# Input projections, rotations and the conformer norm of a two-layer decoder step: PSUM pieces of 352 columns in place of 512, 512 and 32

## What was changed

Every matmul of `product` and of `norm_var` now writes one of three pieces of 352 columns, each in a PSUM bank of its own, and every reader of these banks takes them through a view of three pieces. The number of matmuls, the contraction tiles, the jobs and the semaphores stay the same. Where an output is laid out with a history and by sample (`XBC`, `CC`), the last piece holds 320 columns of the prompt and the 32 of the samples, so the copy takes three instructions in place of two; the feed-forward stage's copy is moved into the same helper as it was. The V projections and the transposes (`turn`) don't change. The diff in full:

```diff
--- before.py
+++ after.py
@@ -48,7 +48,6 @@
 QUARTERS = 4
 QKEYS = PAST_LEN // QUARTERS
 THIRD = TOK // 3
-COLS = [(0, 512), (512, 512), (SEQ, NS)]
 
 
 T_KI, T_QI, T_XBC, T_GATE, T_GLU, T_Z, T_K, T_Q, T_V = 0, 1, 3, 9, 11, 13, 17, 19, 21
@@ -776,9 +775,9 @@
 
                 if n >= 2:
                     await_freed(pe, n - 2)
-                for first, w in COLS:
+                for third in range(3):
                     for k in range(k_tiles):
-                        mm = pe.matmul(job_psum(n, w, first=first), stationary(k), moving(k)[:, first:first + w],
+                        mm = pe.matmul(thirds(n)[:, third, :], stationary(k), third_of(moving(k), third),
                                        start=k == 0, stop=k == k_tiles - 1)
                 mm.then_inc(full[n % 2], 1)
 
@@ -856,9 +855,9 @@
                 squares = norm_tmp(name)[0]
                 for k in range(tiles):
                     pe.wait_ge(ln_sq, k + 1)
-                    for first, w in COLS:
-                        mm = pe.matmul(job_psum(n, w, first=first), norm_width(name)[:, :],
-                                       squares[k % 2][:, first:first + w], start=k == 0, stop=k == tiles - 1)
+                    for third in range(3):
+                        mm = pe.matmul(thirds(n)[:, third, :], norm_width(name)[:, :],
+                                       third_of(squares[k % 2], third), start=k == 0, stop=k == tiles - 1)
                     mm.then_inc(full[n % 2] if k == tiles - 1 else ln_used, 1)
 
             pe.wait_ge(set_up, 1)
@@ -1364,6 +1363,12 @@
             def copy(dst, src):
                 return act.activation(dst, src, ACT.Copy)
 
+            def copy_projected(dst, history, first_sample, seg_len, ps):
+
+                copy(dst[:, history:history + 2 * THIRD].rearrange("p (a b) -> p a b", a=2), ps[:, 0:2, :])
+                copy(dst[:, history + 2 * THIRD:first_sample], ps[:, 2, 0:SEQ - 2 * THIRD])
+                return copy(samples(dst[:, first_sample:], seg_len, history, DEC_SEQ), by_sample(ps[:, 2, SEQ - 2 * THIRD:]))
+
             def high_part(m):
 
                 name = SPLIT[m]
@@ -1430,7 +1435,7 @@
                 rstd = norm_tmp(name)[1]
                 await_full(act, n)
                 act.wait_ge(saved, 8)
-                act.activation(rstd, job_psum(n), ACT.Sqrt, bias=EPSC[:, :]).then_inc(free[n % 2], 1)
+                act.activation(in_thirds(rstd), thirds(n), ACT.Sqrt, bias=EPSC[:, :]).then_inc(free[n % 2], 1)
                 for k in range(tiles):
                     act.wait_ge(ln_mul, k + 1)
                     act.activation(dst[:, k, :], norm_src(name, k), func, bias=params[:, bcol + k:bcol + k + 1],
@@ -1475,21 +1480,16 @@
                     await_full(act, n)
                     if T_XBC <= j < T_GATE:
                         t = j - T_XBC
-                        copy(XBC[:, t, SSD_H:SSD_S0], job_psum(n, SEQ))
-                        copy(samples(XBC[:, t, SSD_S0:], SSD_SEG, SSD_H, DEC_SEQ),
-                             by_sample(job_psum(n, NS, first=SEQ))).then_inc(f, 1)
+                        copy_projected(XBC[:, t, :], SSD_H, SSD_S0, SSD_SEG, thirds(n)).then_inc(f, 1)
                     elif j in (T_GATE, T_GATE + 1):
                         act.wait_ge(hist_set, 1)
-                        act.activation(MIX[:, 6 + j - T_GATE, :], job_psum(n), ACT.Sigmoid).then_inc(f, 1)
+                        act.activation(in_thirds(MIX[:, 6 + j - T_GATE, :]), thirds(n), ACT.Sigmoid).then_inc(f, 1)
                     elif T_Z <= j < T_K:
-                        act.activation(MIX[:, j - T_Z, :], job_psum(n), ACT.Silu).then_inc(f, 1)
+                        act.activation(in_thirds(MIX[:, j - T_Z, :]), thirds(n), ACT.Silu).then_inc(f, 1)
                     else:
                         dst = (T0 if j == T_KI else QI[:, j - T_QI, :] if j < T_XBC
                                else KTL[:, j - T_K, :] if j < T_Q else QT[:, j - T_Q, :])
-                        if n < 2:
-                            copy(in_thirds(dst), thirds(n)).then_inc(f, 1)
-                        else:
-                            copy(dst, job_psum(n)).then_inc(f, 1)
+                        copy(in_thirds(dst), thirds(n)).then_inc(f, 1)
                     if j == T_QI:
 
                         r = slice(DT_ROW, DT_ROW + SSD_HEADS)
@@ -1693,11 +1693,7 @@
                     if name[0] == "up":
                         await_full(act, n)
                         act.wait_ge(u_hist, i + 1)
-                        u, ps = U[:, i % 2, :], thirds(n)
-                        copy(u[:, FFN_H:FFN_H + 2 * THIRD].rearrange("p (a b) -> p a b", a=2), ps[:, 0:2, :])
-                        copy(u[:, FFN_H + 2 * THIRD:FFN_S0], ps[:, 2, 0:SEQ - 2 * THIRD])
-                        copy(samples(u[:, FFN_S0:], FFN_SEG, FFN_H, DEC_SEQ), by_sample(ps[:, 2, SEQ - 2 * THIRD:])
-                             ).then_inc(free[n % 2], 1)
+                        copy_projected(U[:, i % 2, :], FFN_H, FFN_S0, FFN_SEG, thirds(n)).then_inc(free[n % 2], 1)
                         if i % 2:
                             silu_gate(i // 2)
                     if m + 2 < len(SPLIT):
@@ -1717,7 +1713,7 @@
                 await_full(dve, n)
                 for k in range(tiles):
                     s = norm_src(name, k)
-                    dve.tensor_tensor(s, s, job_psum(n), ALU.subtract).then_inc(
+                    dve.tensor_tensor(in_thirds(s), in_thirds(s), thirds(n), ALU.subtract).then_inc(
                         free[n % 2] if k == tiles - 1 else ln_ready, 1)
 
             def norm(name):
@@ -1802,7 +1798,7 @@
                     await_full(dve, n)
                     step.then_wait(dve.scalar_tensor_tensor(out=raw, in0=raw, scalar=scale, in1=c("cos"),
                                                             op0=ALU.mult, op1=ALU.mult))
-                    step.then_wait(dve.scalar_tensor_tensor(out=ROPE, in0=job_psum(n), scalar=scale, in1=c("sin"),
+                    step.then_wait(dve.scalar_tensor_tensor(out=in_thirds(ROPE), in0=thirds(n), scalar=scale, in1=in_thirds(c("sin")),
                                                             op0=ALU.mult, op1=ALU.mult))
                     dve.tensor_tensor(raw, raw, ROPE, ALU.add).then_inc(free[n % 2], 1)
 
@@ -1812,7 +1808,7 @@
                         await_freed(dve, n - 1)
                     step.then_wait(dve.tensor_tensor(T0, raw, c("cos"), ALU.mult))
                     await_full(dve, n)
-                    step.then_wait(dve.tensor_tensor(ROPE1, job_psum(n), c("sin"), ALU.mult))
+                    step.then_wait(dve.tensor_tensor(in_thirds(ROPE1), thirds(n), in_thirds(c("sin")), ALU.mult))
                     dve.tensor_tensor(raw, T0, ROPE1, ALU.add).then_inc(free[n % 2], 1)
 
                 aside, inline = [], []
@@ -1872,10 +1868,10 @@
                     elif name[0] == "dup":
                         dve.wait_ge(angles_loaded, 16)
                         await_full(dve, n)
-                        dve.tensor_tensor(KID, job_psum(n), c("cos"), ALU.mult).then_inc(free[n % 2], 1)
+                        dve.tensor_tensor(in_thirds(KID), thirds(n), in_thirds(c("cos")), ALU.mult).then_inc(free[n % 2], 1)
                     elif name[0] == "rotdup":
                         await_full(dve, n)
-                        dve.tensor_tensor(ROPE1, job_psum(n), c("sin"), ALU.mult).then_inc(free[n % 2], 1)
+                        dve.tensor_tensor(in_thirds(ROPE1), thirds(n), in_thirds(c("sin")), ALU.mult).then_inc(free[n % 2], 1)
                         await_freed(dve, n)
                         await_freed(dve, JOB[("dup",)])
                         step.then_wait(dve.tensor_tensor(KID, KID, ROPE1, ALU.add))
@@ -1909,9 +1905,13 @@
                         if t == 0:
                             dve.wait_ge(hist_set, 1)
                         await_freed(dve, JOB[("in", T_GATE + t)])
-                        dve.tensor_tensor(CC[:, t, CC_H:CC_S0], job_psum(n, SEQ), MIX[:, 6 + t, 0:SEQ], ALU.mult)
+                        two = slice(0, 2 * THIRD)
+                        dve.tensor_tensor(CC[:, t, CC_H:CC_H + 2 * THIRD].rearrange("p (a b) -> p a b", a=2), thirds(n)[:, 0:2, :],
+                                          MIX[:, 6 + t, two].rearrange("p (a b) -> p a b", a=2), ALU.mult)
+                        dve.tensor_tensor(CC[:, t, CC_H + 2 * THIRD:CC_S0], thirds(n)[:, 2, 0:SEQ - 2 * THIRD],
+                                          MIX[:, 6 + t, 2 * THIRD:SEQ], ALU.mult)
                         dve.tensor_tensor(samples(CC[:, t, CC_S0:], CC_SEG, CC_H, DEC_SEQ),
-                                          by_sample(job_psum(n, NS, first=SEQ)), by_sample(MIX[:, 6 + t, SEQ:TOK]),
+                                          by_sample(thirds(n)[:, 2, SEQ - 2 * THIRD:]), by_sample(MIX[:, 6 + t, SEQ:TOK]),
                                           ALU.mult).then_inc(free[n % 2], 1)
                         if t == 0:
```

## The program it belongs to

```python
SEQ, DEC_BATCH, DEC_SEQ, D_MODEL, DEPTH = 1024, 8, 4, 1024, 2

def trunk_layer(x, params, l, pos, ...):
    u = x @ params['w_in'][l]
    z, xbc, dt_raw, q, k, v, qi, ki, wi, glu = jnp.split(u, points, axis=-1)
    xbc, ssd_conv_new = causal_dwconv(xbc, ssd_conv_prev, ...)      # 4 taps, then silu and the SSD scan
    ...
    q, k = rope(q, pos), rope(k, pos)
    qi, ki = rope(qi, pos), rope(ki, pos)
    y_att = attend(q, k, v, qi, ki, wi)                              # 256 best keys per query by the indexer's scores
    gl = glu[..., :CC_WIDTH] * jax.nn.sigmoid(glu[..., CC_WIDTH:])
    c, cc_conv_new = causal_dwconv(gl, cc_conv_prev, ...)            # 31 taps
    y_cc = jax.nn.silu(layer_norm(c, params['cc_ln_g'][l], params['cc_ln_b'][l]))
    mix = jnp.concatenate([y_ssd, y_att, y_cc], axis=-1) @ params['w_out'][l]
    x = layer_norm(ALPHA * x + mix, ...)
    ...                                                              # gated MLP with a width-3 convolution, layer norm
```

## Where the time went without the edit

| | before |
|---|---|
| median of 3 runs | 3407.13 us (3397.21 to 3414.46) |
| the profiled execution | 3391.02 us, span 3389.2 us |
| mean granted TensorE clock | 0.971 of full speed |
| busy: PE | 3175.1 us (94%) |
| busy: DVE | 1871.5 us (55%) |
| busy: ACT | 1210.4 us (36%) |
| busy: POOL | 656.1 us (19%) |
| products by `product` (line 781), PE busy | 634.3 us, 1,944 records |

### Profiler output for the unedited kernel

How to read it: one execution, slowest core, us unless ns; L and a number is a source line. 1 busy time by engine, 2 the same in 40 slices (tenths; PEclk the granted TensorE clock), 3 DMA queues, 4 the chain that set the end, 5 groups by cost and what they waited for, 6 DMA issues and landing times.

```text
span 3389.2 us, 49710 instructions
## 1 busy us (share of the span) xinstructions
PE 3175.1 (94%) x19290; PEld 2596.5 (77%) x19290; DVE 1871.5 (55%) x3006; ACT 1210.4 (36%) x2294; POOL 656.1 (19%) x663
## 2 busy tenths in 40 slices
PE   7899999888899999999999998998798999999997
PEld 4455467557799999999854554775498999999996
DVE  5579784425754433434464996734366543434346
ACT  4256714352521221212243666244434221212223
POOL 0000000020043433324200000001202433324331
PEclk9899999898999999999999999998899999999998
DMA  4111105344011111111121111241710111111111
GB/s 141 48 31 35 39 24 159 96 139 116 13 35 53 35 53 50 35 53 35 63 52 42 37 36 31 87 140 46 223 31 25 35 54 50 35 53 35 56 36 69
DMA packets 168246, 205.74 MB, mean 61 GB/s; under 512 B 61185, under 2 KB 136258, under 8 KB 166850
## 3 DMA queue, kind: packets, MB, share of 16 engines
q1 hardware_dynamic: 155330, 194.08, 19.2%
q10 hardware_dynamic: 12672, 8.39, 0.9%
HBM read 189.33 MB, written 13.08 MB: 60 GB/s over the span
## 4 chain that ended last, share of the span: by engine, by line
PE 75%; DVE 8%; issue 8%; ACT 4%; SPq 2%; DMA 2%; POOL 0%; DVEq 0%; ACTq 0%; POOLq 0%; PEldq 0%
PE PS L800 46%; PE PS L781 9%; PE PS L813 2%; PE PS L882 2%; SPq L455 2%; PE PS L914 2%; DVE MIX L1789 1%; ACT X L1416 1%; PE PS L1010 1%; PE PS L840 1%; PE PS L975 1%; DMA RING<-cache_k 1%; PE PS L1165 1%; PE PS L1076 1%; ACT WORK_parts L1414 1%
## 5 line engine op out<-in xcount | busy, mean ns | idle before, releaser
L800 PE MATMUL PS<-WORK_parts,WHIGH_parts 128*128 128x352 f32 x3936 | 807.3, 326 | 18.9 <-DVE MIX_parts L2330 10.5
L800 PEld LDWEIGHTS PS<-WORK_parts,WHIGH_parts 128*128 128x128 f32 x3936 | 669.6, 190 | 22.8 <-issue 22.8
L800 PE MATMUL PS<-WORK_parts,RING_parts 128*128 128x352 f32 x3024 | 655.9, 325 | 0.0
L781 PE MATMUL PS<-X,RING 128*128 128x512 f32 (+1 forms) x1824 | 591.1, 487 | 7.0 <-DVE WORK L1807 5.2
L781 PEld LDWEIGHTS PS<-X,RING 128*128 128x128 f32 x1824 | 299.5, 191 | 298.5 <-issue 296.3
L800 PEld LDWEIGHTS PS<-WORK_parts,RING_parts 128*128 128x128 f32 x3024 | 520.5, 189 | 0.0
L1789 DVE SCALAR_TENSOR_TENSOR WORK<-WORK,VEC 128x1072 f32<-128x1072 f32 (+1 forms) x236 | 466.6, 1977 | 8.4
L1365 ACT ACTIVATE WORK<-PS 128x32 f32<-128x32 f32 (+8 forms) x444 | 192.4, 491 | 762.8 <-PE PS L800 566.8
L519 POOL TENSOR_TENSOR RING_parts<-RING,WHIGH_parts 128x1024 fp32r<-128x1024 f32 (+2 forms) x184 | 373.1, 2027 | 429.6 <-ACT WHIGH_parts L1365 425.5
L800 PE MATMUL PS<-X_parts,WHIGH_parts 128*128 128x352 f32 x2016 | 436.8, 325 | 0.0
L1787 DVE TENSOR_SCALAR WORK<-WORK,VEC 128x1072 f32<-128x1072 f32 (+1 forms) x90 | 70.3, 781 | 517.1 <-ACT WORK L1365 517.1
(11 more groups left out here) (343 smaller groups left out, 3833.7 us busy)
## 6 DMA issues: line engine op xcount, KB each, us to landing
RING<-w_up SPq DMA_DIRECT2D x88, 512.0 KB, 3.5
RING<-cache_k SPq DMA_DIRECT2D x256, 128.0 KB, 2.2
RING<-cache_v SPq DMA_DIRECT2D x200, 128.0 KB, 2.7
RING<-w_in SPq DMA_DIRECT2D x46, 512.0 KB, 3.5
RING<-w_down SPq DMA_DIRECT2D x80, 256.0 KB, 2.6
RING<-cache_v ACTq DMA_DIRECT2D x56, 128.0 KB, 3.3
RING<-cache_kidx SPq DMA_DIRECT2D x192, 32.0 KB, 1.7
WORK<-w_out SPq DMA_DIRECT2D x12, 512.0 KB, 6.2
```

The lines of the kernel that those rows point to most:

```text
L781: mm = pe.matmul(job_psum(n, w, first=first), stationary(k), moving(k)[:, first:first + w], start=k == 0, stop=k == k_tiles - 1)
L800: mm = pe.matmul(thirds(n)[:, third, :], a, x[:, third * THIRD:(third + 1) * THIRD], start=k == 0 and part == 0, stop=k == tiles - 1 and p ...
```

## Measured

Run time went down by 0.58%.

| | before | after |
|---|---|---|
| median, runs side by side | 3410.29 us (8 runs, 3397.21 to 3414.52) | 3387.02 us (8 runs, 3384.48 to 3388.64) |
| ratio after / before | | 0.9942 (95% interval 0.9926 to 0.9957) |
| profiled execution | 3391.02 us | 3388.09 us |
| mean granted TensorE clock, profiled | 0.971 | 0.963 |

The change is 23 us faster by the medians (15 to 25 us by the interval). The two profiled executions differ by 3 us only, so the stretches have to be compared, not the spans. The level of the kernel before itself moves: beside the experiments further down its median was 3397.23 us (29 runs), 13 us under the one in this table.

A forecast was written before the change was run, and what follows sets the result against it. The prediction took VectorE, busy 38.15 of 40 us, not TensorE's pace, to set the end of the stretch before the mean. Gains of 4.5 + 3 + 1.8 = 9.3 us a layer, 19 us for two, gave 3388 us, range 3370 to 3403.

The forecast's parts named there:

- a sum of 9.3 us a layer: Whole layer: 4.5 us up to the mean, 3 behind it and 1.8 in the index stage; 19 us for two layers.
- Most of TensorE's gain is lost ahead of the mean: Ahead of the conformer mean: most TensorE time saved lies off the path; the remaining 16 us of the stretch are lost.
- forecast 27: Whole layer: 19 projections and some ten small products rid TensorE of about 27 us.
- Up to the mean, 4.5 us forecast: Projections ahead of the conformer mean: only VectorE's early waits can shrink, so the mean starts 4.5 us earlier.
- three early waits on TensorE: VectorE's queue: first convolution product arrives 2.6 us earlier, and the waits of 1.06 and 1.31 us behind it vanish.
- the term of 0.5 us for the third instruction of each copy: Ahead of the mean: the added third instruction of each copy takes back about 0.5 us.
- Behind the mean, 3 us forecast: Behind the conformer mean TensorE leads again: 4 us saved less 1 us for a lower clock.
- 4 us for two projections, mean, variance and two rotations: Behind the conformer mean: these TensorE jobs together save 4 us a layer.
- The 1 us charged for a lower clock: Behind the conformer mean: a lower clock after TensorE's longer wait takes back 1 us.
- The index stage, 1.8 us forecast: Index stage: one projection and two small products save 1.8 us a layer.
- The forecast's other side: Lower clock over many records and three-bank reads lengthening VectorE's chain cost 15 us a layer, giving 3419 us; slower 0.05.
- The reading of the 7.48 us wait: Ahead of the conformer mean: after sixteen projections TensorE waits 7.48 us for the conformer convolution.

## Afterwards

### Why the prediction was right, and which of its terms were off

**The outcome and its cause.** The forecast was 3388 us: 19 us, from a sum of 9.3 us a layer, under the median of before known then (3407.13 us). Side by side the change measured 3387.02 us against 3410.29, ratio 0.9942 (0.9926 to 0.9957), and 17.3 us by the stretches of the traces. That the median lies 1 us from the forecast is in part luck, as the kernel before alone had medians of 3410.29 and 3397.23 us in two sets of runs. The main cause is that the 32-column piece of every product cost four times what its columns would, and went; about a third of what this took off TensorE reached the time, because up to the conformer mean VectorE's queue sets the pace. The end of one projection with the old pieces, from the timelines of PE and PEld of the kernel before, holds the last two records of 512 columns and the sixteen of 32:

```profile
82.99 2.73 PE L781 MATMUL PS<-X,RING 128*128 128x512 f32 x18
85.65 0.69 PE L781 MATMUL PS<-WORK,CONST 64*128 64x512 f32 x1
```

```profile
83.42 0.19 PEld L781 LDWEIGHTS PS<-X,RING 128*128 128x128 f32 x1 [0.24 <-issue]
83.85 1.75 PEld L781 LDWEIGHTS PS<-X,RING 128*128 128x128 f32 x15 [0.24 <-issue]
```

Records of 512 columns start 0.43 us apart here (82.99, 83.42, 83.85), and ahead of each the weight loads sit idle for 0.24 us. The sixteen small ones run from 83.85 us to the next job's start at 85.65, 0.11 us each. By their columns, 32/512 of 0.43, they would be 0.027 us. Their weight loads run without a gap, so the loads fill this time and not the columns. Sixteen of them take 1.8 us a projection in place of 0.4 by their columns, and the difference is what went: 15.53 us became 14.23 us (142.27 us for ten), 1.3 us less. The Trainium skill, TensorE: Matmul & The Clock Gate, section LDWEIGHTS (loading the stationary operand), puts a load of 128 columns at 128/1.2, or 107 ns; the trace agrees with its 0.11 us from start to start.

**Most of TensorE's gain is lost ahead of the mean: right, and shown.** TensorE is rid of 1.3 us for each of 19 projections and about 1.4 us in small products, some 26 us a layer (forecast 27). 21 of them lie ahead of the conformer mean, and the mean came only 5.47 us earlier. With pieces of 352 in those sixteen projections alone the kernel took 3384.84 us against 3397.23 (ratio 0.9961, 0.9950 to 0.9973), and the stretch was 252.39 us, the same as with the whole change. With 40 of the 62 conformer taps a layer left out, the change is worth 19.9 us in that stretch, and the two kernels with that cut differ by 47.0 us (3394.68 and 3347.69). So it is VectorE's queue that withholds some 14 us a layer. This queue holds the convolution and the search, and in the search VectorE and ScalarE take turns.

**Up to the mean, 4.5 us forecast, 5.47 measured.** The forecast let VectorE's queue start earlier by its three early waits on TensorE, and they gave what was summed: the first gated product came 2.6 us earlier, and waits of 1.06 and 1.31 us vanished, 5.0 us together. Two terms were off. The forecast put nothing for a third wait of 0.80 us behind the other two (at 263.05 us, for a copy by ScalarE that had itself waited for TensorE), and it vanished too. And the term of 0.5 us for the third instruction of each copy was mis-sized. VectorE's gated product took 1.24 us in two instructions and 1.30 in three:

```profile
193.66 0.89 DVE L1909 TENSOR_TENSOR WORK<-PS,MIX 128x704 f32<-128x704 f32 x1 [4.03 <-PE PS L780]
194.47 0.48 DVE L1911 TENSOR_TENSOR WORK<-PS,MIX 128x320 f32<-128x320 f32 x1
194.86 0.18 DVE L1913 TENSOR_TENSOR WORK<-PS,MIX 128x32 f32<-128x32 f32 x1
194.96 0.15 DVE L2054 TENSOR_TENSOR WORK<-WORK 128x5 int32<-128x5 f32 x1
```

From 193.66 to 194.96 us is 1.30. Two such products a layer make 0.12 us, and ScalarE's copy went from 1.12 to 1.15 us. With 0.8 us for the third wait and 0.4 us less for the third instructions the forecast's own sum gives 5.7 us; what takes the last 0.2 us back stays open. The Trainium skill, Perfetto Trace Analysis, section Optimizing Scalar/DVE Operations, puts the data-access overhead of one instruction on PSUM at about 125 ns for VectorE and 51 ns for ScalarE. One instruction more cost 60 and 30 ns here, and the measurement decides.

**Behind the mean, 3 us forecast, 1.78 measured.** Both Q projections gave 1.23 us each and the rotation products right behind them 0.17 us each, but the mean and the variance gave nothing, because TensorE waits for VectorE's rotation and centring behind them. Mean to next projection is 7.86 us in both traces, and variance to next projection 4.26 us. Then 1.1 us was lost in a wait that wasn't there before. Timeline of PE, before and after:

```profile
431.49 15.68 PE L781 MATMUL PS<-X,RING 128*128 128x512 f32 x48 [2.37 <-DVE WORK L1807]
...
486.99 2.12 PE L781 MATMUL PS<-WORK,CONST 128*128 128x512 f32 x6
488.95 16.40 PE L882 MATMUL PS<-RING,X 128*128 128x128 f32 x144
```

```profile
425.21 14.44 PE L780 MATMUL PS<-X,RING 128*128 128x352 f32 x48 [1.70 <-DVE WORK L1803]
...
477.82 2.04 PE L780 MATMUL PS<-WORK,CONST 128*128 128x352 f32 x6
480.90 16.39 PE L881 MATMUL PS<-RING,X 128*128 128x128 f32 x144 [1.04 <-DVE WORK L1923]
```

Here the last V projection waits 1.04 us for VectorE's copy of the first. The forecast's term for this part, 4 us for two projections, mean, variance and two rotations, took the mean, the variance and all of TensorE's lead as gain. The 1 us charged for a lower clock was not on the path: the mean's records took longer (6.16 us in place of 5.49), but the projection behind the mean waited for VectorE's rotation in both, 2.37 us before and 1.70 us after.

**The index stage, 1.8 us forecast, 1.40 measured.** A product of six records lost 0.08 to 0.17 us, not 0.25; the projection there gave 1.24 us. Against each other the three misses (1.0 us too little, 1.2 and 0.4 us too much) nearly cancel: 8.65 us a layer in place of 9.3. The size of the sum is in part luck; that VectorE's queue sets the mean is not.

**The forecast's other side did not come.** It had a lower clock over many records and reads of three banks that lengthen VectorE's chain cost 15 us a layer. VectorE was busy for 1872.0 us in place of 1871.5 and ScalarE for 1211.3 in place of 1210.4. The clock did fall behind TensorE's longer waits, and this cost some 3.4 us of TensorE time ahead of the mean, but in slack: the mean came 5.47 us earlier all the same.

**The reading of the 7.48 us wait was wrong.** The forecast put TensorE's wait ahead of the mean down to the conformer convolution. With 52 us less VectorE work a layer and the old pieces, the mean moved by 1.2 us and the time by nothing (ratio 0.9993, 0.9982 to 1.0004). The other path into the mean is ScalarE's, which cannot start before TensorE ends the second K projection: its copy, one more count of the search for five sets of rows, and the bias of the two tiles. ScalarE's timeline after the change shows these pieces:

```profile
409.08 1.03 ACT L1364 ACTIVATE WORK<-PS 128x1056 f32<-128x1056 f32 x1
410.10 0.72 ACT L1545 ACTIVATE WORK<-WORK 128x512 bf16<-128x512 f32 x1
...
414.70 1.13 ACT L1470 ACTIVATE MIX<-MIX,VEC 128x1024 f32<-128x1024 f32 x1
415.74 0.30 ACT L1471 ACTIVATE MIX<-MIX,VEC 128x32 f32<-128x32 f32 x1
415.95 1.13 ACT L1470 ACTIVATE MIX<-WORK,VEC 128x1024 f32<-128x1024 f32 x1
416.99 0.30 ACT L1471 ACTIVATE MIX<-WORK,VEC 128x32 f32<-128x32 f32 x1
```

From the copy to the last bias is 8.2 us. The convolution itself was over long before: in the trace of before VectorE's last tap ends at 387.6 us and the mean starts at 423.63, and in between stand six rounds of the search, 5.62 us each, in which VectorE waits 2.60 us for ScalarE's counts. After the change these 36 us are the same (381.3 to 417.35). So before the change two paths ended within 1.2 us of each other: TensorE's sixteen projections with this tail (256.7 us), and VectorE's queue (257.9 us). The change shortened the first to 236.8 us and could shorten the second only by its early waits, to 252.4. TensorE's longer wait came to 18.9 us in layer one, spread over five places, not to 24. The earlier mean accounts for 1 us of the difference. Another 3.4 us went into slower records: the projection behind a wait of 3.88 us ran 1.7 us longer than the others, and the three behind a wait of 2.25 us took 44.53 us, also 1.7 us more than three at the pace of the ten.

**The medians moved by 23 us, the two traces by 3.** The traces agree with the touched stretches, 17.3 us, and differ in parts that no edit touched: the first matmul of the index stage came 1.1 us later, and the rest of layer one took 13.5 us more. An unchanged copy of the kernel before spanned 3402.9 us in its trace, against 3389.2, with touched stretches equal to 0.1 us; 6.8 us of that sat in one stage that read the cached values at a granted clock of 0.81 in place of 0.90. In layer one the part that took 13.5 us more, 1192.7 us, took 1179.1, 1185.3 and 1190.2 us in three traces with the old pieces and 1184.1 and 1188.2 us in two others with new ones. So most of the 13.5 us is spread between executions; some 3 us might be the change's, and that was not separated.

### What to carry to other kernels

Pieces that fill a PSUM bank and leave a small rest can pay far more for the rest than its columns, as every piece loads its weights anew; here 1,056 columns as 3 x 352 cost 14.2 us a projection against 15.5 as 512, 512 and 32, with 0.03 to 0.06 us for one more instruction where a reader had to be split. Before summing such a gain, look at what the next engine is doing in the same stretch: with VectorE busy 38 of 40 us, 5.5 of 21 us came through, and 19.9 once its work was cut. Several paths can be nearly equal: taking 52 us a layer off VectorE alone gained nothing clear of noise (2.4 us by the stretches), the smaller pieces alone 17.3 us, and both together 48.6 us (ratio 0.9851 to before), so measure a second lever on top of the first before dropping it.

### What the runs showed of the hardware that was not expected

TensorE ran slower right behind quite short waits. These are stretches of the kernel after (length, PE, PEld, DVE, ACT and POOL busy, granted clock, DMA share, GB/s), around its wait of 3.88 us at 321.9 us, its wait of 2.25 us ahead of 359.87 us, and around the mean:

```profile
321.00:325.00 4.00, 0.86 (x3) 0.19 (x2) 3.76 (x10) 4.00 (x9) 0.00 (x0) 1.00 0.43 128
325.00:329.00 4.00, 3.25 (x7) 2.04 (x8) 3.86 (x5) 1.85 (x5) 0.55 (x2) 0.69 0.01 3
329.00:333.00 4.00, 4.00 (x13) 2.48 (x12) 3.72 (x14) 3.48 (x9) 0.00 (x0) 0.88 0.02 6
...
355.00:359.00 4.00, 2.62 (x9) 1.33 (x7) 3.75 (x10) 4.00 (x9) 0.00 (x0) 1.00 0.07 11
359.00:363.00 4.00, 3.13 (x7) 1.96 (x8) 3.76 (x13) 2.63 (x6) 0.00 (x0) 0.71 0.34 120
363.00:367.00 4.00, 4.00 (x13) 2.44 (x13) 3.86 (x5) 2.80 (x6) 0.00 (x0) 0.86 0.00 0
...
413.00:417.00 4.00, 0.00 (x0) 0.00 (x0) 1.68 (x6) 4.00 (x8) 0.19 (x1) 0.50 0.00 0
417.00:421.00 4.00, 3.65 (x6) 2.19 (x7) 3.92 (x10) 0.29 (x2) 0.00 (x0) 0.50 0.00 0
```

The granted clock stayed at full (1.00, 2.4 GHz) in the 4 us that hold most of the wait of 3.88 us. In the next two stretches its mean was 0.69 and 0.88, so part of them ran at 1.2 GHz, and the projection behind the wait took 16.13 us in place of 14.44. A wait of 2.25 us was followed by 0.71 and 0.86, and the three projections behind it took 44.53 us in place of some 42.8. Behind 11.18 us of idle time the mean ran at 0.50, the level of 1.2 GHz. After a wait of 1.31 us and one of 0.26 us the next projection took 14.44 us. All of it fell into slack here. Layer two shows the same (16.13 us behind 3.90 us, 44.53 us behind 2.24 us, 14.44 us behind 1.29 us).
